# Output projection of a hybrid layer as 2x2 block products with seven multiplications, and a weight ring of three places

## The chip, the cores and the metric

The kernel runs on one core of one Trainium2 chip. The metric is the device time of one execution in microseconds (us), the median over several runs; lower is better. The profile is one execution recorded by the hardware profiler. Engines: PE is TensorE's matmuls and PEld its weight loads, DVE is VectorE, ACT is ScalarE, POOL is GpSimd, SP is SyncE, which here only issues DMA transfers. "SPq" and "ACTq" are the issuing sides of SP and ACT.

## The reference, cut to what matters

One inference step of one layer over 288 tokens (256 of a prompt, 32 of a sample), all in float32. A combined projection `u @ w_in` feeds an RWKV-7 branch (a), a sparse attention (b), a memory attention (m) and three gates. What the change touches comes behind the branches:

```python
mixed = (gates[:, :, 0] * (o_a @ lw['p_a']) + gates[:, :, 1] * (o_b @ lw['p_b'])
         + gates[:, :, 2] * (o_m @ lw['p_m']))
h = x + mixed @ lw['w_o']                      # (288 x 2048) @ (2048 x 2048)
h = h + _hier_moe(_rmsnorm(h, lw['g_ffn']), lw)
```

The product with `w_o`, with the residual `x`, gives `h`; a router and a mixture of 16 experts follow, of which each token uses two.

## The kernel before, in words

Every engine has its own program, written out by hand in the order in which it runs; semaphores join them. Tokens lie along the free axis: a tile of activations is 128 features by 288 tokens, and 16 such tiles make the 2048 features.

**The weight ring.** All large weights up to the experts reach the PE through a ring of `RING = 4` places of 128 x 4096 float32 (2 MB) in on-chip memory. SP loads 80 strips, numbered 0 to 79, each in two DMAs of 1 MB (L454), into place `n % RING`. Before strip `n` is issued, SP waits in `strip()` until the PE has used up strip `n - RING`; the first `RING` strips need no wait. SP's queue is in order. A wide strip is 256 output columns, that is two units of 16 matmuls each on the PE, each unit 128 features by 288 tokens. Strips 0 to 23 are columns of `w_in` and `w_mem_kv` (`front()`), 24 to 35 the RWKV columns, 36 to 67 four strips for each of eight pairs of heads (gates, `p_b` beside `p_m`), 68 to 71 `p_a`, and 72 to 79 `w_o`. Strip 4 is narrow: 96 columns and 32 columns, for one unit only (unit 8). On the PE, units run in the order of their numbers: strip 0 feeds units 0 and 1, strip 1 units 2 and 3, strip 2 units 4 and 5, strip 3 units 6 and 7, strip 4 unit 8, strip 5 units 10 and 11. From unit 10 on they are cut into quarters (`fill`, L783) and put between the steps of the sparse attention. The PE waits for the whole strip before the first matmul of it.

**What else moves at the start.** After unit 3 the PE multiplies out a bias table; DVE copies it to `brow`, and POOL writes it 128 times over into DRAM (`dram_bias`, in the trace `bias_rows`), eight source partitions of 2,560 bytes to 128 places each, 2.5 MB in one DMA (L627). DVE waits for its end (`brow_out`) before it starts on the attention's scores (L1771 and L1775).

**The output projection.** `p_a` is multiplied in 16 tiles (L1098); DVE adds each to the mixed tokens `MX` (L2048, L2050). Then PE, ACT and DVE meet at a barrier (`phase_end`, `phase_wait`), for which SP waits too. For each of 16 tiles `m` of `h` the PE does 16 matmuls of a 128x128 piece of `w_o` with 288 columns of `MX` (L1131), then three transposes of the residual `x` into a bank (L1138, `res_mm`), then the router's work for tile `m - 1` (L1112, L1120, L1122). ACT copies the transposed residual out (L1590, `xts`), and DVE forms `h = 0.5 * bank + xTs` (L2066, `h_tile`). The residual is fetched from DRAM by two DMAs for each 512 features, which ACT issues behind the barrier (`x_chunk`, L1573 and L1574); the first chunk is awaited by the first residual transpose (`xr_in`). Behind the barrier SP also issues two of the first nine expert weights (`slot_fill`), which go through L536.

**The experts.** Nine places of 2 MB (`MS`) hold expert weights, four of them the ring's; SP refills each as the PE frees it.

A float32 matmul stands in the trace as two PE instructions ("passes"), each with a weight load of its own; a transpose stands as one.

Of the kernel before, what the change touches and what calls it, by code (L numbers as in the profile page):

```python
# [56 lines left out]

RING = 4
STRIP = 256

K_ID, K_BLK, K_ONE, K_M2, K_ID64, K_M1T, K_LV = 0, 128, 256, 384, 512, 576, 640
# [52 lines left out]
def build(nc, a, o):  # L114

    ctx = ExitStack()
    with ctx:
# [133 lines left out]
        def g0_tile(n):  # L251
# [6 lines left out]
        MS = (cut(SC, 4608, 4096), cut(Z_t, 8192, 4096), cut(Z_t, 0, 4096), cut(Z_t, 4096, 4096),  # L258
              *(cut(ring[s], 0, 4096) for s in range(4)), cut(SC, 0, 4096))
        NSLOT = len(MS)  # L260
# [13 lines left out]
        xTs = cut(Z_t, 12800, 2, T)  # L274
        hTt = cut(Z_t, 13376, 2, T)
        wr = cut(Z_t, 14336, KC, LOGITS)
# [23 lines left out]
        sel = cut(SC, 11328, 3, P)  # L300
        gB = (CON[:, K_M2:K_M2 + 512], Z_t[:, 15424:15936], ring[2][:, 0:1024])
        gB2 = ring[2][:, 1024:1536]

# [122 lines left out]
        def _(sp):  # L426
# [125 lines left out]
            for k in range(4, 8):  # L552
                sp.wait_ge(*freed(R_END - RING + k - 4))
                slot_fill(k)
            sp.wait_ge(s("wo_mm"), KC)
            slot_fill(8)

# [180 lines left out]
        def _(pe):  # L738
# [229 lines left out]
            for j in range(PAIRS):  # L968
# [9 lines left out]
                def four_mms(u, k):  # L978
                    q, kind, t = UNITS[u]
                    b = bank[u % 2]  # L980
                    if k == 0:
                        unit_waits(u, q)
                    g = kind[0] == "g"
                    last = KC if g else 8
                    k0, z0 = (0, Z_Q) if kind == "pb" else (8, Z_MQ)
                    for c in range(4 * k, 4 * k + 4):
                        if g:
                            ins = mm(b[:, 0:T], rslot[q][:, c, P * t:P * t + P], uT[:, c, :], start=c == 0, stop=c == last - 1)  # L988
                        else:
                            ins = mm(b[:, 0:T], rslot[q][:, k0 + c, P * t:P * t + P], Z[:, z0 + c, :], start=c == 0, stop=c == last - 1)  # L990
                    if 4 * k + 4 == last:
                        ins.then_inc(s("mg_mm"), 1)
# [98 lines left out]
            for q in range(4):  # L1091
                pe.wait_ge(*slot_full(R_PA + q))
                wv = cut(ring[q], 0, 8, 512)
                for t in range(4):
# [11 lines left out]
            def router(m):  # L1106

                pe.wait_ge(s("h_tile"), m + 1)
                if m == 0:
                    pe.wait_ge(s("wr_g"), 1)  # L1110
                h = hTt[:, m % 2, :]
                mm(bank[2][0:LOGITS, 0:T], wr[:, m, :], h, start=m == 0, stop=m == KC - 1)  # L1112
# [11 lines left out]

            for m in range(KC):
                if m % 2 == 0:
                    pe.wait_ge(*slot_full(R_WO + m // 2))
                if m >= 2:
                    pe.wait_ge(s("h_tile"), m - 1)
                for c in range(KC):  # L1130
                    ins = mm(bank[m % 2][:, 0:T], rslot[(m // 2) % 4][:, c, P * (m % 2):P * (m % 2) + P], MX[:, c, :], start=c == 0, stop=c == KC - 1)  # L1131
                ins.then_inc(s("wo_mm"), 1)
# [7 lines left out]
                if m:  # L1140
                    router(m - 1)
            router(KC - 1)
# [224 lines left out]
            pe.wait_ge(s("sq_done"), 32)  # L1367
            mm(bank[5][:, 0:1], M32, ssq[:, 2, 0:1], start=True, stop=True).then_inc(s("fin_mm"), 1)

        @block.scalar  # L1370
        def _(act):
# [212 lines left out]

            act.wait_ge(s("wr_g"), 1)
            for m in range(KC):
                act.wait_ge(s("res_mm"), m + 1)
                if m >= 2:
                    act.wait_ge(s("h_tile"), m - 1)
# [3 lines left out]
                if m % 4 == 1 and m > 4:  # L1593
                    for tt in range(2):
                        token_squares(False, 4 * tt + m // 4 - 1)
                if m == KC - 2:
                    A(dummy[:, 0:1], vec["eps"][:, 0:1], ACT.Sqrt)
            act.wait_ge(s("tail_mm"), KC)
# [67 lines left out]
        def _(dve):  # L1666
# [378 lines left out]
            for n in range(KC):  # L2045
# [3 lines left out]
                dr()  # L2049
                V.tensor_tensor(MX[:, n, :], MX[:, n, :], g0, ALU.add)  # L2050
            phase_end(dve, 1)
            phase_wait(dve, 1)
# [4 lines left out]
            dr()  # L2057
            dve.sem_inc(s("wr_g"), 1)
            V.memset(rsm, 1.0)
            V.memset(lgt, 0.0)  # L2060
            for m in range(KC):
                dve.wait_ge(s("wo_mm"), m + 1)
                dve.wait_ge(s("xts"), m + 1)
                if m >= 2:
                    dve.wait_ge(s("tail_mm"), m - 1)
                V.scalar_tensor_tensor(hTt[:, m % 2, :], bank[m % 2][:, 0:T], 0.5, xTs[:, m % 2, :], ALU.mult, ALU.add).then_inc(s("h_tile"), 1)  # L2066
                g = (m if m == KC - 1 else m - 1) // 4
                if m == KC - 1 or (m and m % 4 == 0):
                    dve.wait_ge(s("tail_mm"), 4 * g + 4)
                    for tt in range(2):  # L2070
                        V.tensor_copy(H[:, tt, 512 * g:512 * g + 512], bank[(3, 6)[tt]][:, :]).then_inc(s("tok_ev"), 1)
            V.tensor_copy(H2, bank[7][:, :]).then_inc(s("tok_ev"), 1)
# [82 lines left out]
            def out_norm(tt):  # L2155
# [4 lines left out]
                else:  # L2160
                    dve.wait_ge(s("fin_mm"), 1)
                    V.tensor_copy(rsm[:, 2:3], bank[5][:, 0:1])
# [187 lines left out]
```

## Time and profile before

| what | value |
|---|---|
| median of 3 runs | 2080.16 us (2079.96 to 2083.39) |
| span of the profiled execution | 2085.3 us |
| PE busy in it | 2014.2 us, 97% |
| DVE, ACT busy | 607.3 us, 255.4 us |
| output projection with residual and router's matmuls | 1421.8 to 1577.3 us of the span |
| experts | about 1604 us to the end |

The page gives the profiled execution's span, from the first to the last instruction; that is the time of this execution that can be set beside the runs, and it is 5.1 us above their median. Places in the program are given as microseconds from the span's start.

### The profile page before, as it was taken

Reading aid. Unit: us, or ns where it says so; the run is one execution under the profiler, and the core shown is the slowest. Engines: PE = TensorE matmul, PEld = TensorE weight load, DVE = VectorE, ACT = ScalarE, POOL = GpSimd, SP = SyncE. Lnnn points to the kernel's source line nnn. Section 1 sums busy time; section 2 is a strip of 40 time slices with the busy share of each in tenths; the row PEclk is TensorE's granted clock in tenths of the full one; section 3 lists DMA queues with packets and bytes.
Section 4 is the critical chain, followed back from the end, with each engine's and each line's share of the span. In section 5 each row is a group of like instructions: output and inputs, shape, how many; then the busy total and the mean of one; then the engine's idle time right before and its main releaser. Section 6 shows DMA issues by size and latency. Waiting matters only on the chain.

```text
span 2085.3 us, 26545 instructions
## 1 busy us (share of the span) xinstructions
PE 2014.2 (97%) x11181; PEld 1349.9 (65%) x11181; DVE 607.3 (29%) x1625; ACT 255.4 (12%) x619; POOL 63.9 (3%) x119
## 2 busy tenths in 40 slices
PE   8999999999999999999999999999996999898997
PEld 6767888777777777777777777777773333333332
DVE  3063222212122443534535435321103222121212
ACT  2221112121110010110101101000001000000002
POOL 0010000000000000000000000000000000000000
PEclk9999999999999999999999999999997999999999
DMA  9573434443234133331332314266433999999997
GB/s 301 107 218 123 137 121 156 127 135 108 85 122 157 50 126 96 113 126 42 126 118 91 126 42 141 105 222 219 156 140 131 428 426 428 428 427 427 428 422 278
DMA packets 196698, 404.45 MB, mean 194 GB/s; under 512 B 11648, under 2 KB 166112, under 8 KB 181472
## 3 DMA queue, kind: packets, MB, share of 16 engines
q1 hardware_dynamic: 187616, 379.50, 49.9%
q0 software_dynamic: 6304, 19.14, 3.4%
q10 hardware_dynamic: 2656, 4.06, 0.6%
q8 instruction: 90, 1.47, 0.3%
q14 instruction: 32, 0.26, 0.0%
HBM read 392.01 MB, written 10.67 MB: 193 GB/s over the span
## 4 chain that ended last, share of the span: by engine, by line
PE 89%; DMA 7%; DVE 1%; issue 1%; SPq 1%; DVEq 0%; another core or an unknown queue 0%; ACT 0%; ACTq 0%
PE bank L783 20%; PE bank L988 19%; PE bank L990 6%; PE bank L1218 6%; PE bank L1131 6%; PE bank L780 5%; PE bank L1251 3%; DMA Z<-in_w 3%; PE bank L1098 3%; PE bank L1268 2%; DMA ring<-in_w 2%; PE bank L1201 2%; PE bank L1039 1%; PE bank L1033 1%; DMA SC<-in_w 1%
## 5 line engine op out<-in xcount | busy, mean ns | idle before, releaser
L783 PE MATMUL bank<-uT,ring 128*128 128x288 f32 x1728 | 439.1, 410 | 0.5 <-DVE uT L1693 0.5
L988 PE MATMUL bank<-uT,ring 128*128 128x288 f32 x1536 | 406.4, 414 | 0.0
L783 PEld LDWEIGHTS bank<-uT,ring 128*128 128x128 f32 x1728 | 324.9, 191 | 91.8 <-issue 6.6
L988 PEld LDWEIGHTS bank<-uT,ring 128*128 128x128 f32 x1536 | 282.6, 190 | 79.0 <-issue 3.1
L990 PE MATMUL bank<-Z,ring 128*128 128x288 f32 x512 | 140.5, 417 | 0.0
L1131 PE MATMUL bank<-SC,ring 128*128 128x288 f32 x512 | 128.4, 409 | 1.1 <-DVEq L355 1.1
L780 PE MATMUL bank<-ring,Z 128*128 128x256 f32 x512 | 117.4, 382 | 0.0
L1131 PEld LDWEIGHTS bank<-SC,ring 128*128 128x128 f32 x512 | 96.0, 190 | 29.6 <-DVEq L355 1.6
L1218 PE MATMUL bank<-ring,Z 128*64 128x512 f32 x352 | 105.8, 630 | 8.2 <-issue 8.2
L990 PEld LDWEIGHTS bank<-Z,ring 128*128 128x128 f32 x512 | 92.7, 189 | 25.6 <-issue 1.4
L780 PEld LDWEIGHTS bank<-ring,Z 128*128 128x128 f32 x512 | 95.4, 190 | 16.1 <-issue 2.3
L1218 PE MATMUL bank<-Z 128*64 128x512 f32 x256 | 89.0, 613 | 4.1 <-issue 4.1
L1543 ACT ACTIVATE Z<-bank 128x288 f32<-128x288 f32 x48 | 19.7, 411 | 584.0 <-PE bank L988 584.0
L2243 DVE TENSOR_TENSOR uT<-uT,bank 128x512 f32<-128x512 f32 x63 | 43.3, 688 | 116.2 <-PE bank L1268 116.2
L1218 PEld LDWEIGHTS bank<-ring,Z 128*64 128x64 f32 x352 | 33.0, 145 | 56.8 <-issue 56.7
L1098 PE MATMUL bank<-Z,ring 128*128 128x288 f32 x256 | 62.3, 406 | 0.5 <-issue 0.5
L1218 PE MATMUL bank<-SC,Z 128*64 128x512 f32 x160 | 57.9, 605 | 4.1 <-issue 4.1
L1098 PEld LDWEIGHTS bank<-Z,ring 128*128 128x128 f32 x256 | 48.6, 190 | 14.3 <-issue 1.0
L1268 PE MATMUL bank<-SC 128*128 128x512 f32 (+1 forms) x168 | 56.9, 601 | 0.0
L1218 PEld LDWEIGHTS bank<-Z 128*64 128x64 f32 x256 | 27.1, 141 | 42.3 <-issue 42.3
L1706 DVE TENSOR_TENSOR SC<-SC 128x287 f32<-128x287 f32 (+1 forms) x27 | 12.4, 458 | 144.5 <-ACT SC L1418 144.2
L2066 DVE SCALAR_TENSOR_TENSOR Z<-bank,Z 128x288 f32<-128x288 f32 x16 | 7.3, 458 | 140.9 <-ACT Z L1590 118.2
(411 smaller groups left out, 1953.9 us busy)
## 6 DMA issues: line engine op xcount, KB each, us to landing
ring<-in_w_in SPq DMA_DIRECT2D x102, 1024.0 KB, 8.1
ring<-in_w SPq DMA_DIRECT2D x40, 2048.0 KB, 31.1
Z<-in_w SPq DMA_DIRECT2D x31, 2048.0 KB, 30.3
SC<-in_w SPq DMA_DIRECT2D x21, 2048.0 KB, 29.4
ring<-in_w_mem_kv SPq DMA_DIRECT2D x16, 1024.0 KB, 6.6
ring<-in_w_o SPq DMA_DIRECT2D x16, 1024.0 KB, 7.8
ring<-in_p_b SPq DMA_DIRECT2D x8, 1024.0 KB, 5.4
ring<-in_p_m SPq DMA_DIRECT2D x8, 1024.0 KB, 8.0
```

Of the source, the lines that this page charges most:

```text
L780: ins = mm(bank[t][:, 0:STRIP], muT[:, c, P * t:P * t + P], rslot[q][:, c, :], start=c == 0, stop=c == KC - 1)
L783: ins = mm(b[:, 0:T], rslot[q][:, c, P * t:P * t + P], uT[:, c, :], start=c == 0, stop=c == KC - 1)
L988: ins = mm(b[:, 0:T], rslot[q][:, c, P * t:P * t + P], uT[:, c, :], start=c == 0, stop=c == last - 1)
L990: ins = mm(b[:, 0:T], rslot[q][:, k0 + c, P * t:P * t + P], Z[:, z0 + c, :], start=c == 0, stop=c == last - 1)
L1033: ins = mm(bank[2][hs, CH * c:CH * c + CH], Gm[hs, c, 0, 0:CH], TT[hs, 0, c, :], start=True, stop=True)
L1098: ins = mm(bank[n % 2][:, 0:T], wv[:, c, P * t:P * t + P], Z[:, Z_R + c, :], start=c == 0, stop=c == 7)
L1131: ins = mm(bank[m % 2][:, 0:T], rslot[(m // 2) % 4][:, c, P * (m % 2):P * (m % 2) + P], MX[:, c, :], start=c == 0, stop=c == KC - 1)
L1201: ins = mm(bank[2 + w][sides[x], :], XG[:, 4 * q + c, sides[x]], wv[:, x, c, :], start=q == 0 and c == 0, stop=q == 3 and c == 3)
L1218: ins = mm(bank[2 + w][sides[x], :], XG[:, 8 * h + c, sides[x]], wv[x][:, c, :], start=st < 2 and c == 0, stop=st >= 2 and c == 7)
L1251: ins = mm(bank[4 + b][sides[x], :], HS[:, 2 * h + c, sides[x]], wv[x][:, c, 512 * b:512 * b + 512], start=h == 0 and c == 0, stop=h == 1 ...
L1268: ins = mm(b[p0:p0 + tn, :], GP[:, i % 2, t0:t0 + tn], Yk[:, 512 * g:512 * g + 512], start=True, stop=True)
L2243: V.tensor_tensor(h, h, bank[SCB[n]][:, :], ALU.add).then_inc(s("sc_add"), 1)
```

## The change

`w_o` is cut, strip by strip, into 2 x 2 blocks: the two halves of its 2048 rows by the two halves of a strip's 256 columns. The tokens are cut in two halves of 144. The 2 x 2 product of blocks, which takes eight block products, is done with seven and some sums (Winograd's form of Strassen's method). Each of the seven is eight matmuls of a 128x128 weight piece with 144 columns. Sums of tokens (`FS1`, `FS2`, `FS4`, and one in place in `MX`) are made once, by four DVE instructions of 144 columns for each of the last eight `p_a` tiles. Sums of weight blocks are made by DVE in place in the ring, four instructions of 8 x 128 columns a strip. Products are put together by ACT (three copies of 144 columns a strip) and DVE. The sums of tokens lie in a buffer of the size of a ring place (`FORM`), and the ring has three places in the whole program.

```diff
-RING = 4
+RING = 3
 STRIP = 256
+HT = T // 2
...
+        FORM_t = sb("FORM", KC * STRIP)
...
-                return s("wo_mm"), 2 * (n - R_WO + 1)
+                return s("st_mm"), 7 * (n - R_WO + 1)
...
-            for n in range(4):
+            for n in range(3):
                 strip(R_WO + n, halves(a["w_o"][0], n * STRIP))
             phase_wait(sp, 1)
             for k in range(2, 4):
                 slot_fill(k)
-            for n in range(4, 8):
+            for n in range(3, 8):
                 strip(R_WO + n, halves(a["w_o"][0], n * STRIP))
...
+            def wo_product(n, x, w, tokens, joined=False):
+
+                b = bank[(7 * n + (4 if joined else x)) % 2]
+                for c in range(8):
+                    ins = mm(b[:, 0:HT], w[:, c, :], tokens[:, c, :], start=c == 0 and not joined, stop=c == 7, skip_group_check=joined)
+                ins.then_inc(s("st_mm"), 1)
+
+            for n in range(8):
+                b11, b12, b21, b22 = quarters((R_WO + n) % RING)
+                pe.wait_ge(*slot_full(R_WO + n))
+                if n:
+                    pe.wait_ge(s("st_dve"), 8 * n - 1)
+                wo_product(n, 0, b11, MX[:, 0:8, LO])
+                residual(2 * n)
+                if n:
+                    pe.wait_ge(s("st_dve"), 8 * n)
+                else:
+                    pe.wait_ge(s("mx_forms"), 8)
+                wo_product(n, 1, b22, FS4)
+                pe.wait_ge(s("st_act"), 3 * n + 1)
+                wo_product(n, 2, b21, MX[:, 8:16, LO])
+                if n:
+                    router(2 * n - 2)
+                pe.wait_ge(s("st_act"), 3 * n + 2)
+                pe.wait_ge(s("st_dve"), 8 * n + 1)
+                wo_product(n, 3, b12, MX[:, 0:8, HI])
+                residual(2 * n + 1)
+                pe.wait_ge(s("st_dve"), 8 * n + 4)
+                wo_product(n, 4, b22, FS1)
+                if n:
+                    router(2 * n - 1)
+                pe.wait_ge(s("st_act"), 3 * n + 3)
+                wo_product(n, 5, b11, FS2)
+                pe.wait_ge(s("st_dve"), 8 * n + 6)
+                wo_product(n, 6, b21, MX[:, 8:16, HI], joined=True)
...
+                dve.wait_ge(*slot_full(R_WO + n))
+                V.tensor_tensor(b12, b22, b12, ALU.subtract).then_inc(s("st_dve"), 1)
+                dr()
+                dve.wait_ge(s("st_mm"), 7 * n + 1)
+                V.tensor_tensor(b11, b12, b11, ALU.add).then_inc(s("st_dve"), 1)
+                dr()
+                dve.wait_ge(s("st_mm"), 7 * n + 2)
+                V.tensor_tensor(b22, b22, b11, ALU.subtract).then_inc(s("st_dve"), 1)
+                dve.wait_ge(s("st_mm"), 7 * n + 3)
+                dve.wait_ge(s("st_act"), 3 * n + 1)
+                V.scalar_tensor_tensor(q[:, 0, LO], bank[(7 * n + 2) % 2][:, 0:HT], 0.5, q[:, 0, HI], ALU.mult, ALU.add).then_inc(s("st_dve"), 1)
+                V.tensor_tensor(b21, b11, b21, ALU.subtract).then_inc(s("st_dve"), 1)
...
+                V.tensor_tensor(q, q, xTs, ALU.add).then_inc(s("h_tile"), 2)
```

**SP's queue at the start.** The rows are SP's transfers from strip 1 to strip 6 (before) and from strip 1 to strip 5 (after); `z_mm` counts finished units, and two rows of 128x8x256 are one strip. Before:

```order
L454 DMA ring<-in_w_in 128x8x256 x2
L429 DMA SC<-in_mem_prompt 128x2x2048
L454 DMA ring<-in_w_in 128x8x256 x4
L454 DMA ring<-in_w_in 128x16x96 [waits z_mm]
L454 DMA ring<-in_w_in 128x16x32
L454 DMA ring<-in_w_in 128x8x256 [waits z_mm]
L454 DMA ring<-in_w_in 128x8x256
L454 DMA ring<-in_w_in 128x8x256 [waits z_mm]
L454 DMA ring<-in_w_in 128x8x256
```

After:

```order
L465 DMA ring<-in_w_in 128x8x256 x2
L440 DMA SC<-in_mem_prompt 128x2x2048
L465 DMA ring<-in_w_in 128x8x256 x2
L465 DMA ring<-in_w_in 128x8x256 [waits z_mm]
L465 DMA ring<-in_w_in 128x8x256
L465 DMA ring<-in_w_in 128x16x96 [waits z_mm]
L465 DMA ring<-in_w_in 128x16x32
L465 DMA ring<-in_w_in 128x8x256 [waits z_mm]
L465 DMA ring<-in_w_in 128x8x256
```

Strip 3 (the second half of the "x4" before) has moved behind the first wait for units, and each strip behind it has taken the place of its successor: the narrow strip 4 stands at the second wait, strip 5 at the third, where strip 6 stood.

**PE's queue at the start of the output projection.** `xr_in0` is the arrival of the first residual chunk, `ring_full0` that of the first `w_o` strip, `phase_done` the barrier. Before:

```order
L1131 MATMUL bank<-SC,ring 128x288 [waits ring_full0,phase_done]
L1131 MATMUL bank<-SC,ring 128x288 x15
L1138 MATMUL bank<-CON,NK 128x128 [waits xr_in0]
L1138 MATMUL bank<-CON,NK 128x128
L1138 MATMUL bank<-CON,NK 128x32
L1131 MATMUL bank<-SC,ring 128x288 x16
```

After:

```order
L1151 MATMUL bank<-SC,ring 128x144 [waits ring_full0,phase_done]
L1151 MATMUL bank<-SC,ring 128x144 x7
L1144 MATMUL bank<-CON,NK 128x128 [waits xr_in0]
L1144 MATMUL bank<-CON,NK 128x128
L1144 MATMUL bank<-CON,NK 128x32
L1151 MATMUL bank<-FORM,ring 128x144 [waits mx_forms]
L1151 MATMUL bank<-FORM,ring 128x144 x7
L1151 MATMUL bank<-SC,ring 128x144 [waits st_act]
```

The wait for the residual chunk stood behind 16 matmuls of 288 columns and now stands behind 8 of 144.

## Rows read from the trace of the kernel before

**Rows 1.** The page: the chain that ended last, by engine.

```profile
PE 89%; DMA 7%; DVE 1%; issue 1%; SPq 1%; DVEq 0%; another core or an unknown queue 0%; ACT 0%; ACTq 0%
```

**Rows 2.** Busy time by stretch: output projection, then experts.

```profile
core 0: us, PE busy (x) PEld busy (x) DVE busy (x) ACT busy (x) POOL busy (x), PEclk, DMA share, GB/s
1421.80:1577.30 155.50, 154.46 (x656) 109.80 (x656) 11.85 (x26) 12.40 (x30) 2.19 (x3) 1.00 0.47 163
...
1616.00:2064.00 448.00, 423.74 (x1871) 158.65 (x1871) 86.78 (x174) 34.60 (x60) 6.69 (x7) 0.98 1.01 424
```

**Rows 3.** PE's timeline at the projection's start: start us, us, engine, line, what, [idle before].

```profile
1421.81 8.03 PE L1131 MATMUL bank<-SC,ring 128*128 128x288 f32 x32 [1.12 <-DVEq L355]
1430.85 0.61 PE L1138 MATMUL bank<-CON,NK 128*128 128x128 f32 x3 [1.01 <-DMA NK<-in_x_sample]
1431.39 8.03 PE L1131 MATMUL bank<-SC,ring 128*128 128x288 f32 x32
1439.26 0.56 PE L1138 MATMUL bank<-CON,NK 128*128 128x128 f32 x3
...
1441.04 2.21 PE L1131 MATMUL bank<-SC,ring 128*128 128x288 f32 x8
```

**Rows 4.** The page's group of the `p_a` matmuls: busy us, mean ns.

```profile
L1098 PE MATMUL bank<-Z,ring 128*128 128x288 f32 x256 | 62.3, 406 | 0.5 <-issue 0.5
```

**Rows 5.** Sixteen transposes of 128 columns on PE's timeline.

```profile
74.56 1.91 PE L800 MATMUL bank<-CON,SC 128*128 128x128 f32 x16
```

**Rows 6.** Loads of weights of the same line: duration ns min/median/max.

```profile
L800 PEld LDWEIGHTS bank<-CON,SC x32: 139/140/142, 57.2 to 76.1; 128*128 128x128 f32 x32
```

**Rows 7.** DVE groups by shape: busy us, mean ns.

```profile
L2050 DVE TENSOR_TENSOR SC<-SC,Z 128x288 f32<-128x288 f32 x16 | 7.3, 458 | 1.5
...
L1716 DVE TENSOR_TENSOR SC<-VEC,SC 128x1 f32<-128x1 f32 x26 | 4.2, 160 | 1.9
...
L2184 DVE SCALAR_TENSOR_TENSOR uT<-uT,Z,ring 128x1024 f32<-128x1024 f32 x2 | 2.6, 1285 | 0.3 <-issue 0.2
```

**Rows 8.** Ring transfers issued from 40 to 42 us: time to landing.

```profile
DMA to landing us min/median/max: 8.2/8.6/9.0
```

**Rows 9.** Ring transfers issued from 56 to 57 us: first and last issue, landing.

```profile
L454 SPq DMA_DIRECT2D ring<-in_w_in x2: 368/476/583, 56.2 to 56.6; - x2
...
DMA to landing us min/median/max: 5.2/11.6/18.1
```

**Rows 10.** The same from 74.5 to 76 us.

```profile
L454 SPq DMA_DIRECT2D ring<-in_w_in x2: 368/2591/4814, 74.8 to 75.2; - x2
...
DMA to landing us min/median/max: 9.7/27.1/44.5
```

**Rows 11.** POOL's bias table transfer: first and last issue.

```profile
L627 POOL DMA_DIRECT2D bias_rows<-NK x1: 1087/1087/1087, 58.5 to 58.5; - x1
...
DMA to landing us min/median/max: 54.9/54.9/54.9
```

**Rows 12.** ACT's timeline where unit 8 ends.

```profile
99.79 0.41 ACT L1418 ACTIVATE Z<-bank 80x288 f32<-80x288 f32 x1 [7.35 <-PE bank L783]
```

**Rows 13.** Busy time by stretch, columns as in rows 2, around the first scores.

```profile
113.00:115.00 2.00, 0.00 (x0) 0.00 (x0) 1.20 (x3) 0.40 (x1) 1.26 (x3) 0.98 1.02 324
115.00:121.70 6.70, 6.65 (x16) 3.24 (x18) 3.14 (x7) 2.00 (x6) 6.70 (x14) 0.50 1.06 289
```

**Rows 14.** Ring transfers issued from 738 to 742 us (pair loop): landing.

```profile
DMA to landing us min/median/max: 5.4/9.3/11.9
```

**Rows 15.** The chain in order of time: start us, us, what.

```profile
759.30 7.96 PE bank L988 x32
...
1895.24 7.02 PE bank L1218 x32
...
1917.56 4.14 issue
1921.69 9.89 PE bank L1218 x32
```

More of the change, by code:

```diff
@@ L258, in build @@
         MS = (cut(SC, 4608, 4096), cut(Z_t, 8192, 4096), cut(Z_t, 0, 4096), cut(Z_t, 4096, 4096),
-              *(cut(ring[s], 0, 4096) for s in range(4)), cut(SC, 0, 4096))
+              *(cut(ring[s], 0, 4096) for s in (2, 0, 1)), cut(FORM_t, 0, 4096), cut(SC, 0, 4096))
         NSLOT = len(MS)
@@ L274, in build, with quarters @@
         xTs = cut(Z_t, 12800, 2, T)
-        hTt = cut(Z_t, 13376, 2, T)
+        hq = [cut(SC, 10240 + 2 * T * x, 2, T) for x in range(2)]
+        LO, HI = slice(0, HT), slice(HT, T)
+        FS1, FS2, FS4 = (cut(FORM_t, 8 * HT * x, 8, HT) for x in range(3))
+        def quarters(sl):
+            w = rslot[sl]
+            return w[:, 0:8, 0:P], w[:, 0:8, P:2 * P], w[:, 8:16, 0:P], w[:, 8:16, P:2 * P]
         wr = cut(Z_t, 14336, KC, LOGITS)
@@ L300, in build @@
         sel = cut(SC, 11328, 3, P)
-        gB = (CON[:, K_M2:K_M2 + 512], Z_t[:, 15424:15936], ring[2][:, 0:1024])
-        gB2 = ring[2][:, 1024:1536]
+        gB = (CON[:, K_M2:K_M2 + 512], Z_t[:, 15424:15936], ring[1][:, 0:1024])
+        gB2 = ring[1][:, 1024:1536]
         u2T = cut(Z_t, 0, KC, T)
@@ L549, in _ @@
                 slot_fill(k)
-            for n in range(4, 8):
+            for n in range(3, 8):
                 strip(R_WO + n, halves(a["w_o"][0], n * STRIP))
-            for k in range(4, 8):
+            for k in range(4, 7):
                 sp.wait_ge(*freed(R_END - RING + k - 4))
                 slot_fill(k)
-            sp.wait_ge(s("wo_mm"), KC)
-            slot_fill(8)
+            for k in range(7, 9):
+                slot_fill(k)
             def gains():
@@ L1092, in _ @@
                 pe.wait_ge(*slot_full(R_PA + q))
-                wv = cut(ring[q], 0, 8, 512)
+                wv = cut(ring[(R_PA + q) % RING], 0, 8, 512)
                 for t in range(4):
@@ L1123, in router, with residual @@
                 ins.then_inc(s("tail_mm"), 1)
[L1125 to L1132, printed above, removed]
+            def residual(m):
                 g = m // 4
@@ L1367, in _ @@
             pe.wait_ge(s("sq_done"), 32)
-            mm(bank[5][:, 0:1], M32, ssq[:, 2, 0:1], start=True, stop=True).then_inc(s("fin_mm"), 1)
+            mm(bank[5][:, 0:1], M32, ssq[:, 2, 0:1], start=True, stop=True).then_inc(s("rt_mm"), 1)
         @block.scalar
@@ L1583, in token_squares, with residual @@
                 A(junkq, H[:, tt, 512 * g:512 * g + 512] if tt < 2 else H2, ACT.Square, accum_out=ssq[:, tt, g:g + 1]).then_inc(s("sq_done"), 1)
-            act.wait_ge(s("wr_g"), 1)
-            for m in range(KC):
+            act.wait_ge(s("mx_forms"), 9)
+            def residual(m):
                 act.wait_ge(s("res_mm"), m + 1)
                 if m >= 2:
-                    act.wait_ge(s("h_tile"), m - 1)
+                    act.wait_ge(s("h_tile"), m // 2 * 2)
                 A(xTs[:, m % 2, :], bank[4 + m % 2][:, 0:T], ACT.Copy).then_inc(s("xts"), 1)
@@ L1592, in _ @@
                     x_chunk(m // 4 + 2)
-                if m % 4 == 1 and m > 4:
+            for n in range(8):
+                q = hq[n % 2]
+                if n >= 2:
+                    act.wait_ge(s("tail_mm"), 2 * n - 2)
+                act.wait_ge(s("st_mm"), 7 * n + 1)
+                A(q[:, 0, HI], bank[7 * n % 2][:, 0:HT], ACT.Copy, scale=0.5).then_inc(s("st_act"), 1)
+                residual(2 * n)
+                act.wait_ge(s("st_mm"), 7 * n + 2)
+                A(q[:, 1, LO], bank[(7 * n + 1) % 2][:, 0:HT], ACT.Copy, scale=0.5).then_inc(s("st_act"), 1)
+                act.wait_ge(s("st_mm"), 7 * n + 4)
+                A(q[:, 1, HI], bank[(7 * n + 3) % 2][:, 0:HT], ACT.Copy, scale=0.5).then_inc(s("st_act"), 1)
+                residual(2 * n + 1)
+                if n >= 3 and n % 2:
                     for tt in range(2):
-                        token_squares(False, 4 * tt + m // 4 - 1)
-                if m == KC - 2:
-                    A(dummy[:, 0:1], vec["eps"][:, 0:1], ACT.Sqrt)
+                        token_squares(False, 4 * tt + (n - 3) // 2)
+            A(dummy[:, 0:1], vec["eps"][:, 0:1], ACT.Sqrt)
             act.wait_ge(s("tail_mm"), KC)
@@ L2057, in _, with token_rows @@
             dr()
-            dve.sem_inc(s("wr_g"), 1)
+            dve.sem_inc(s("mx_forms"), 1)
             V.memset(rsm, 1.0)
             V.memset(lgt, 0.0)
[L2061 to L2071, printed above, removed]
+            def token_rows(g):
+                dve.wait_ge(s("tail_mm"), 4 * g + 4)
+                for tt in range(2):
+                    V.tensor_copy(H[:, tt, 512 * g:512 * g + 512], bank[(3, 6)[tt]][:, :]).then_inc(s("tok_ev"), 1)
```

47 lines of the change are left out of this document (40 added, 7 removed).

## Prediction

> **What bounds the kernel now.** I read the chain that ended last first: PE holds 89% of it [rows 1], so a microsecond of PE time, or of PE waiting, is a microsecond of the result, unless the stage behind it has slack. The busy times by stretch say where that could be. The projection's stretch is 155.5 us long with PE busy for 154.5 of it, at full clock, and the DMA engines less than half busy. The experts' stretch runs at a DMA share of 1.01 and 424 GB/s [rows 2]: it is bound by its 2 MB weight transfers, and those start when the PE frees the first expert place. It has no slack at its front, so whatever shifts its start shifts the end by as much. Between the start and the projection the waits of the PE are few; that makes every one that the ring of three adds count. So three places are priced: the projection, its start, and the ring everywhere else.
>
> **The projection, pass by pass.** Before, it has 16 x 16 matmuls of two passes, 512; after, 8 x 7 x 8 x 2 = 896 of half the columns. A pass of 288 columns takes 62.3 / 256 = 0.243 us [rows 4]. No row has 144 columns. Sixteen transposes with 128-column weights and 128 moving columns take 1.91 us [rows 5]; without the last one's own 0.27 us, fifteen steps of 0.109 us, the least that a step with a full weight load takes here. A straight line between 128 and 288 columns gives 0.1225 us at 144; the bounds are 0.109 and, if a pass costs as much as before, 0.243. I take 0.1225, because 144 lies next to 128. Seven products are then 7 x 16 x 0.1225 = 13.7 us a strip.
>
> Residual and router stay: from 1439.26 to 1441.04 us, 1.8 us a tile [rows 3], twice a strip. A run of matmuls that restarts behind them loses 0.1 us (8.03 us for 32 passes against 31 x 0.243 + 0.41 [rows 3, 4]); four restarts a strip, 0.4 us. Sum: 13.7 + 3.6 + 0.4 = 17.7 us a strip, against 2 x 9.65 = 19.3 (1431.39 to 1441.04 [rows 3]). The gain is 1.6 us a strip.
>
> **The sums on DVE.** One element takes 0.16 us and 288 take 0.46 [rows 7], so 144 take 0.31 and 576 some 0.76; 1,024 take 1.29 [rows 7]. A strip's work is 4 x 1.29 + 3 x 0.31 + 2 x 0.46 + 0.76, some 7.8 us and 0.7 for the copies of tokens that were there before: half of 17.7. On the path it would be only where a product waits for a sum. Walked through: the fifth product needs the third weight sum and the third product's evacuation, done 7 us into the strip, and starts at 10; the seventh needs the fifth's evacuation, 0.7 us, and has the sixth product, 2 us, as cover; the second needs the former strip's last evacuation, 0.5 us, and has the first product. I price these at nothing. If a handover lacked its cover, it would cost about a weight sum, 1.3 us; three a strip, 31 us in all. The extra token sums are hidden under the 3.9 us of a `p_a` tile, but for the last tile's: four steps of 0.31 with drains, 1.6 us on the way to the barrier.
>
> **The projection's start.** The first product now ends 2 us behind the barrier, not 7.9, and the first residual transpose still waits for its chunk, which came at 1430.85, nine us behind the barrier [rows 3]. The barrier's 1.6 us vanish in this wait, as the chunk shared the DMA engines with a `w_o` strip issued before the barrier; I let it land at the same moment (at worst 1.6 us later). So the second product starts where the second tile started, at 1431.4, and 5.5 us of PE idleness stand where one us did. After an idle 4.1 us in the experts' stage, 32 passes took 9.89 us where 7.02 is usual [rows 15]: 2.9 us to the clock. I take that (nothing at least). From 1431.4: 6 products 11.8, one residual and restarts 0.7, seven strips 123.9, the last sums 1.5, the last two routers 2.6, the clock 2.9: the end is at 1574.8 in place of 1577.3 [rows 2]. **The projection brings 2.5 us, at best 6 to 8.**
>
> **The ring of three.** Each strip is issued when the strip three places ahead is used up, so in time it takes the slot of its successor. Almost everywhere that is harmless: a strip's landing takes 8 to 12 us, and it gets two strips' time on PE. The tightest place in the pair loop is the first strip of the next pair, issued where its successor was, from 738 us on; it and its neighbour would land within 12 us [rows 14], and the pair's first merge matmul stands at 759.3 [rows 15].
>
> Not harmless is the start. POOL's bias transfer is issued at 58.5 and takes 54.9 us, to 113.4 [rows 11]. Strip 5 was issued at 56.2 and landed within 18.1 us [rows 9], because most of it was through; strip 6 was issued at 74.8, and its second half took 44.5 us, until 119.7 [rows 10]. Nothing waited for it, since PE came to strip 6 later. After the change these slots hold other strips. The narrow strip 4 goes at 56.2; it took 9 us elsewhere [rows 8], so it lands by about 65, and if its tail is caught, it has until unit 8 starts, 32 passes ahead of 99.4, at 91.6. **Strip 5 goes at 74.8 and lands at 119.7, and PE needs it when unit 8 ends, at 99.4** (ACT's copy of it starts at 99.79 [rows 12], and its last pass runs 0.41 us [rows 4]). PE's program is in order: it stands for 20.3 us.
>
> Some comes back. Before, PE waited 2.1 us at 113 for the scores, which DVE could not start until the bias transfer was over, and then ran 6.7 us at half clock [rows 13], 3.35 us lost. Afterwards that transfer is over when PE gets there. The half clock behind a standstill stays, of which I take 3.0. So the shift is 20.3 - 2.1 - 3.35 + 3.0 = 17.9 us; bounds 14.9 (no clock loss) and 20.3 (nothing comes back).
>
> The Trainium skill gives for a transfer about 2.0 us and its bytes at 436 GB/s (DMA: Bandwidth & Descriptors, "Anatomy of one DMA"). By that rule strip 5's 2 MB would land about 7 us after issue, an estimate, PE would not wait, and the whole would be the 2.5 us gained in the projection. The 44.5 us of rows 10, taken by 1 MB beside another queue's transfer, speak against it here.
>
> **Sum.** 17.9 - 2.5 = +15.4 us. The working is on the profiled execution, whose span of 2085.3 us is 5.1 above the median; I put the difference on the median: 2080.2 + 15.4 = **2095.6 us**.
>
> **The rivals.**
> *No standstill at the start.* If strip 5 lands before 99.4, the change does what it says: 2080.2 - 2.5 = 2077.7, and about 2072 with the start of the projection also cheaper. For it: most ring transfers land in 8 to 9 us [rows 8]. Against: the one row for this very slot, 44.5 us. It decides at a landing 24.6 us after issue. 13%.
> *The standstill is taken up later.* If a stage between 125 us and the projection waits for something other than PE, part of the 17.9 us disappears and the result lies within 4 us of before. Against: PE's share of the chain. 6%.
> *Weight loads become the bound.* Loads double in number per column streamed. If they don't run beside one another, a pass takes a whole load. With the 0.14 us of rows 6 that is 896 x 0.018 = 16 us more, 2111. Against: these same loads follow each other in 0.109 us [rows 5, 6]. 6%. The Trainium skill (Perfetto Trace Analysis, "Identifying the Most-Contended Engine") takes the summed time of weight loads as the measure of PE's room; by it 896 loads would leave less room than 512 did. Rows 5 and 6 show loads overlapping, so that sum overstates it here.
> *Sums on the path.* Three uncovered handovers a strip, 31 us, 2127. Against: the covers above. 5%.
> The forecast keeps 70%.
>
> **Range and chances.** A measurement of this kernel can tell about 0.2%, 4 us, from no change. Faster: the first rival, 0.13; same: the second, 0.06; slower: the rest, 0.81. The forecast's own bounds are 2080.2 + 14.9 - 8 = 2087 and 2080.2 + 20.3 + 1.6 = 2102. Of the other cases, the nearest on either side are partial ones: a landing a few us earlier, or restarts at all seven products (24 x 0.1 = 2.4 us). The range is 2085 to 2105.
>
> **What the profile will show.** Right: PE idle from 99.4 to about 119.7 before L783 with a ring transfer as releaser; matmuls of 144 columns 0.12 us apart; some 5 us before the first residual transpose; strips of 17.7 us; the experts' stretch as long as before. Wrong: no wait at 99; products apart by 0.14 us or more; a DVE sum as releaser inside a strip; PE waits in the pair loop for the ring.

## The result and the profile after

The changed kernel takes **2106.03 us** (median of 4 runs, 2102.24 to 2107.51) against 2081.77 (2079.96 to 2084.95) for the kernel before on the same chip: a ratio of 1.0117, 95% interval 1.0100 to 1.0133, or 24 us slower. The forecast was +15.4 us: the sign and the place were right, the size was not.

Read from top to bottom, the profile shows where the time is. First the page of the changed kernel: the totals and the granted clock in 40 slices (PEclk, in tenths of full speed).

```profile
span 2105.0 us, 27527 instructions
PE 2010.9 (96%) x11565; PEld 1371.5 (65%) x11565; DVE 667.3 (32%) x1721; ACT 262.0 (12%) x643; POOL 63.7 (3%) x119
PEclk9989999999899999999999999998997999999999
```

The totals alone say little: PE is busy 3 us less than before and the span is 20 us longer. PEclk has an 8 in the third slice, in the eleventh and in the 28th, where the projection begins; the kernel before has a 9 in all three. The chain that ended last, in order of time (start us, us, what), names two transfers in the part before the experts:

```profile
74.56 43.26 DMA ring<-in_w_in
117.86 7.15 PE bank L794 x16
...
1444.00 9.04 DMA NK<-in_x_sample
```

The first is the second half of strip 5, issued at 74.56 and landed 43.3 us later, as its slot did before [rows 10]. The second is the last part of the residual's first chunk, the 64 KB of the sample's tokens. PE's timeline at the projection (start us, us, engine, line, operation, in brackets the idle time before it) shows what the chunk costs:

```profile
1439.80 1.13 PE L1110 MATMUL bank<-Z,ring 128*128 128x288 f32 x4
1443.52 2.90 PE L1151 MATMUL bank<-SC,ring 128*128 128x144 f32 x16 [2.59 <-DVEq L366]
1453.09 0.93 PE L1144 MATMUL bank<-CON,NK 128*128 128x128 f32 x3 [6.67 <-DMA NK<-in_x_sample]
1453.95 4.21 PE L1151 MATMUL bank<-FORM,ring 128*128 128x144 f32 x16
1457.95 4.39 PE L1151 MATMUL bank<-SC,ring 128*128 128x144 f32 x32
...
1597.28 0.41 PE L1134 MATMUL bank<-CON,SC 128*32 128x128 f32 x2
```

`p_a` ends at 1440.9, the projection at 1597.7: 156.8 us, where the kernel before needs 156.6, from 1420.7 to 1577.3 [rows 2, 3]. Sixteen passes at 1453.95 took 4.21 us, twice what they take elsewhere. Busy time by stretch (columns as in rows 2) tells why, and that it doesn't last:

```profile
103.60:117.80 14.20, 0.00 (x0) 0.00 (x0) 0.00 (x0) 0.00 (x0) 4.80 (x10) 0.50 0.71 166
104.00:110.00 6.00, 0.00 (x0) 0.00 (x0) 0.00 (x0) 0.00 (x0) 0.00 (x0) 0.50 0.51 60
564.50:574.40 9.90, 9.90 (x32) 7.90 (x33) 0.00 (x0) 2.00 (x4) 0.00 (x0) 0.50 0.01 2
1453.10:1458.50 5.40, 5.40 (x22) 5.00 (x23) 0.30 (x1) 0.70 (x2) 0.00 (x0) 0.50 1.03 404
1468.65:1486.54 17.89, 17.89 (x132) 15.50 (x131) 7.31 (x10) 1.69 (x5) 0.00 (x0) 1.00 0.47 151
1636.00:2084.00 448.00, 425.62 (x1869) 158.98 (x1868) 86.93 (x174) 34.59 (x60) 6.68 (x7) 0.97 1.01 424
```

A full strip (1468.65 to 1486.54) takes 17.89 us, all of it PE busy at full clock, with DVE busy for 7.31. The experts' stretch runs at 424 GB/s as before [rows 2]. So of the span's 20 us nothing arises in full strips or in the experts. What is lost is lost at strip 5, in a stretch at half clock at 564 us, where the change touches nothing, and at the projection's start, where the gain of seven strips is used up. While PE stands for strip 5 (104 to 110 us) the DMA engines are busy for half of their time and move 60 GB/s, against 424 in the experts: the strip is late though their total rate is not used up.

### The profile page after: what moved, and what is told of

Read it like the earlier page. It is cut to its first block, busy times and chain, and to the rows that moved or that the text cites. A ratio compares the mean times of both kernels' runs of the same rounds, so it can differ in the third digit from the quotient of the medians.

```text
span 2105.0 us, 27527 instructions
## 1 busy us (share of the span) xinstructions
PE 2010.9 (96%) x11565; PEld 1371.5 (65%) x11565; DVE 667.3 (32%) x1721; ACT 262.0 (12%) x643; POOL 63.7 (3%) x119
## 4 chain that ended last, share of the span: by engine, by line
PE 88%; DMA 9%; DVE 1%; issue 1%; DVEq 0%; ACT 0%; SPq 0%; ACTq 0%
PE bank L794 19%; PE bank L1000 19%; PE bank L1002 6%; PE bank L1151 6%; PE bank L1259 5%; PE bank L791 5%; PE bank L1292 3%; PE bank L1110 3%; PE bank L1309 3%; DMA SC<-in_w 3%; PE bank L1242 2%; DMA Z<-in_w 2%; DMA ring<-in_w_in 2%; DMA ring<-in_w 1%; PE bank L1045 1%; PE bank L1051 1%
## 5 line engine op out<-in xcount | busy, mean ns | idle before, releaser
L794 PE MATMUL bank<-uT,ring 128*128 128x288 f32 x1728 | 443.6, 413 | 19.3 <-DMA ring<-in_w_in 18.7
L1259 PE MATMUL bank<-ring,Z 128*64 128x512 f32 x256 | 92.8, 628 | 8.3 <-issue 8.3
L1151 PE MATMUL bank<-SC,ring 128*128 128x144 f32 x512 | 68.5, 290 | 2.6 <-DVEq L366 2.6
L1151 PEld LDWEIGHTS bank<-SC,ring 128*128 128x128 f32 x512 | 65.2, 192 | 4.4 <-DVEq L366 3.0
L1110 PE MATMUL bank<-Z,ring 128*128 128x288 f32 x256 | 62.3, 407 | 0.5 <-issue 0.5
L1760 DVE TENSOR_TENSOR SC<-SC 128x287 f32<-128x287 f32 (+1 forms) x27 | 12.4, 458 | 149.1 <-ACT SC L1459 148.8
L1259 PEld LDWEIGHTS bank<-ring,Z 128*64 128x64 f32 x256 | 27.8, 145 | 48.4 <-issue 48.4
L1151 PE MATMUL bank<-FORM,ring 128*128 128x144 f32 x384 | 55.2, 299 | 0.0
```

The costliest lines, as they stand in the source:

```text
L1110: ins = mm(bank[n % 2][:, 0:T], wv[:, c, P * t:P * t + P], Z[:, Z_R + c, :], start=c == 0, stop=c == 7)
L1151: ins = mm(b[:, 0:HT], w[:, c, :], tokens[:, c, :], start=c == 0 and not joined, stop=c == 7, skip_group_check=joined)
L1259: ins = mm(bank[2 + w][sides[x], :], XG[:, 8 * h + c, sides[x]], wv[x][:, c, :], start=st < 2 and c == 0, stop=st >= 2 and c == 7)
```

## The experiments

All ratios are to runs of the kernel before on the same chip, with 95% intervals. The medians of that kernel are 2081.8 to 2082.9 us on the chips used, so medians from different chips can be set beside each other to about 1 us.

| kernel | median us | ratio |
|---|---|---|
| ring3_only | 2101.58 | 1.0093 (1.0076 to 1.0110) |
| four_until_pa | 2084.18 | 1.0009 (0.9999 to 1.0019) |
| late_residual | 2096.27 | 1.0063 (1.0044 to 1.0082) |
| four_and_late | 2079.98 | 0.9979 (0.9966 to 0.9992) |
| small_bias | 2081.74 | 0.9999 (0.9989 to 1.0009) |
| after_again | 2106.44 | 1.0120 (1.0103 to 1.0137) |
| three_chunk | 2097.66 | 1.0078 (1.0061 to 1.0095) |
| three_late_chunk | 2093.43 | 1.0049 (1.0032 to 1.0065) |
| four_late_chunk | 2070.70 | 0.9948 (0.9931 to 0.9965) |
| more_dve | 2071.71 | 0.9953 (0.9937 to 0.9970) |

**ring3_only: the ring without the projection.** The kernel before, with

```diff
-RING = 4
+RING = 3
...
+        FORM_t = sb("FORM", KC * STRIP)
...
-              *(cut(ring[s], 0, 4096) for s in range(4)), cut(SC, 0, 4096))
+              *(cut(ring[s], 0, 4096) for s in (2, 0, 1)), cut(FORM_t, 0, 4096), cut(SC, 0, 4096))
...
```

> The projection stays as it was (16 tiles of 16 matmuls); only the ring has three places, and the spare place is given to the expert weights. Theory A (the loss is made by the ring at the start: strip 5 behind POOL's bias transfer, and the half-clock stretches behind the standstill, and the projection is worth nothing either way): the shift before the projection is that of the changed kernel's trace, 20 us, so about 2081.8 + 20 = 2102 us. As the prediction had it (ring +17.9 us): 2099.7. Rival B (the ring costs little, the loss is made in the projection): 2082 to 2086.

Measured: 2101.58 us, 18.9 us more than before (15.8 to 22.9). PE's waits from 95 to 130 us (line waited for, total, times, longest) hold the strip, and its timeline shows the old projection's start untouched:

```profile
PE bank L784 <- DMA ring<-in_w_in: 19.6, 1, 19.6
```

```profile
1433.65 2.83 PE L1100 MATMUL bank<-Z,ring 128*128 128x288 f32 x11
1437.61 8.03 PE L1133 MATMUL bank<-SC,ring 128*128 128x288 f32 x32 [1.13 <-DVEq L356]
1446.25 0.61 PE L1140 MATMUL bank<-CON,NK 128*128 128x128 f32 x3 [0.61 <-DMA NK<-in_x_sample]
```

So most of the loss is the ring's, as theory A and the prediction had it; rival B falls. What is missing to 2106.2 (the mean of the changed kernel's two medians, here and in after_again), 4.6 us, is the projection's by the medians.

**four_until_pa: the place given back for as long as it is free.** `FORM` holds nothing until `p_a`, so it can be a fourth ring place for strips 0 to 67.

```diff
+        rplace = [cut(t_, 0, KC, STRIP) for t_ in (*ring, FORM_t)]
...
+        def place(n):
...
+            return n % 4 if n < R_PA else n % RING
...
-                sl = n % RING
-                if n >= RING:
-                    sp.wait_ge(*freed(n - RING))
+                sl = place(n)
+                if former(n) is not None:
+                    sp.wait_ge(*freed(former(n)))
...
```

> The changed kernel, but the place that is kept for the token sums serves as a fourth ring place until the strips of p_a; the seven products stay. Theory A: no wait for a strip at 99 us, no long half-clock stretch at 561 us, and the projection alone is left: 0 by the changed kernel's trace (shift 20.25 us where it starts, 20.4 where it ends), 2082 us; by the prediction's -2.5 us, 2079.3. Rival B (sums and handovers in the projection cost the time): 2090 or more. Rival C (three places also cost something at p_a and w_o): 2084 to 2088.

Measured: 2084.18 us, 22 us less than the changed kernel and within 0.2% of before. The wait at 99 us is gone. Rival B falls. The time lies at the lower end of rival C's range, but the trace speaks against C: PE waits for no strip, and `p_a` ends at 1418.3 us. The projection still brings nothing (157.3 us from `p_a`'s end to its own end), and its timeline has the wait for the chunk again:

```profile
1420.86 2.23 PE L1161 MATMUL bank<-SC,ring 128*128 128x144 f32 x16 [2.58 <-DVEq L375]
1431.14 0.93 PE L1154 MATMUL bank<-CON,NK 128*128 128x128 f32 x3 [8.05 <-DMA NK<-in_x_sample]
1432.00 4.21 PE L1161 MATMUL bank<-FORM,ring 128*128 128x144 f32 x16
```

**late_residual and four_and_late: the wait moved behind five products.** The first two residual tiles of strip 0 go behind its fifth product, on PE and on ACT; in the first kernel with three places, in the second with the four of above.

```diff
                 wo_product(n, 0, b11, MX[:, 0:8, LO])
-                residual(2 * n)
+                if n:
+                    residual(2 * n)
...
                 wo_product(n, 4, b22, FS1)
                 if n:
                     router(2 * n - 1)
+                else:
+                    residual(0)
+                    residual(1)
...
```

> The changed kernel with the first two residual tiles moved behind the fifth product of strip 0, so that PE doesn't stand 6.7 us for their chunk. Theory A2 (the projection's gain was eaten by this wait and by the 13.7 us at half clock behind it): strip 0 goes from 25 us to about 18, 7 us less, about 2099 us. If only the wait goes and the clock stays low: 3 to 4 us less. Rival (the sums on DVE set the pace of strip 0 anyway, or the clock falls for the barrier's wait and not for this one): 2104 to 2106.

> Both edits: four places until p_a, first residuals behind the fifth product. If the two costs are separate and add: 2082 - 7 = 2075 us, 7 us faster than before. If the standstill at the start only moves to another stage: over 2085.

Measured: 2096.27 and 2079.98 us, 9.9 and 4.2 us less than without the edit. The mean of the two is the 7 expected, but neither hits it, and four_and_late misses its 2075. In the traces the edit is worth about the same in both: from `p_a`'s end to the projection's end it is 153.1 and 153.2 us, against 156.8 above and 157.3 in four_until_pa. The timeline of late_residual shows that the wait is shorter and not gone: five products later PE still stands 4 us for the same chunk.

```profile
1447.22 2.12 PE L1151 MATMUL bank<-FORM,ring 128*128 128x144 f32 x16
1453.36 1.79 PE L1144 MATMUL bank<-CON,NK 128*128 128x128 f32 x6 [4.02 <-DMA NK<-in_x_sample]
```

**small_bias: why strip 5 is late.**

```diff
-            pload(dram_bias, brow[0:H_B, :].unsqueeze(1).to_broadcast([H_B, P, BW]), "brow_out")
+            pload(dram_bias[0:1], brow[0:1, :].unsqueeze(1).to_broadcast([1, P, BW]), "brow_out")
...
-                src = bass.AP(tensor=dram_bias.tensor, offset=h * P * BW + 128, ap=[[BW - 1, TS], [1, LS]])
+                src = bass.AP(tensor=dram_bias.tensor, offset=128, ap=[[BW - 1, TS], [1, LS]])
```

> The changed kernel, three places and seven products as they are; POOL writes the bias table of one head only (an eighth of the 2.5 MB) and all heads read that one, so seven heads' bias is left out of the result. Theory A (strip 5 is late because it shares the DMA engines with this transfer): strip 5, issued at 74.6, lands in 8 to 9 us like other ring transfers, PE doesn't stand at 99 us, and the time is that of four places until p_a, 2084 us, or up to 2 us less. Rival (strip 5 is late because its place comes free too late, whatever else is transferred): PE stands for most of 19 us, 2100 or more.

Measured: 2081.74 us, 24 us under the changed kernel and the same as before. Strip 5's two DMAs, issued from 73.5 us on, landed thus, and PE's longest wait from 60 to 140 us is 0.3 us. The second row is POOL's, which by then loads the table back in pieces:

```profile
DMA to landing us min/median/max: 5.9/9.1/12.4
```

```profile
71.15 7.65 POOL L638 DMA_DIRECT2D Z<-bias_rows  x15 [13.29 <-DMA bias_rows<-NK]
```

The slot is the same. The smaller bias transfer was over at 71 us, before strip 5 was issued, and the strip took 12.4 us beside POOL's loads in place of 43.3. That the place comes free late does no harm by itself. Not all of the 24 us is this wait: with the table written early, PE waits at most 0.3 us for the scores, which took 2.1 us in the kernel before, and `p_a` ends at 1412.0 us, sooner than in any other run here.

**after_again and before_again: how much of a difference is one execution.** Both kernels once more, unedited.

> The changed kernel once more, for a second profile. The first shows 13.7 us at half clock from 561 us, where two kernels with three places and the same shift show 3.4 us. If the long stretch belongs to one execution: 3.4 us here, a span some 5 us under 2105.0, and a median of 2100 to 2104. If it belongs to this kernel: about 13.7 us again and 2106.

> The kernel before once more, for a second profile: its first profiled span, 2085.3, lies 5 us above the median of its runs. If that execution was a long one: a span of 2078 to 2081, with the difference in one place (the half-clock stretch at 115 us, 6.8 us in the first profile, is the candidate, worth at most 3.4). If not: 2085 again.

Measured: 2106.44 us with a span of 2104.9; the kernel before took 2084.39 in its one run, with a span of 2082.6. Of the changed kernel's expectation one half came true: the stretch at 564 us is at full clock this time (the row below, against 0.50 above). The other failed: the span is not 5 us shorter, it is the same, and the median lies above the expected 2100 to 2104. The kernel before came out between its two expected spans.

```profile
564.50:574.40 9.90, 9.90 (x60) 8.45 (x60) 0.00 (x0) 2.14 (x4) 0.00 (x0) 1.00 0.01 2
```

What was saved there was lost again at the projection, where the chunk landed 3.3 us later against the end of `p_a`:

```profile
1435.73 1.13 PE L1110 MATMUL bank<-Z,ring 128*128 128x288 f32 x4
1439.46 2.23 PE L1151 MATMUL bank<-SC,ring 128*128 128x144 f32 x16 [2.59 <-DVEq L366]
1452.28 0.93 PE L1144 MATMUL bank<-CON,NK 128*128 128x128 f32 x3 [10.60 <-DMA NK<-in_x_sample]
...
1597.00 0.41 PE L1134 MATMUL bank<-CON,SC 128*32 128x128 f32 x2
```

From `p_a`'s end to the projection's end it is 160.5 us here, 3.9 more than before's 156.6. The second profile of the kernel before has `p_a` end at 1418.15, 2.5 us sooner than the first, and the same wait for the chunk:

```profile
1419.28 8.03 PE L1131 MATMUL bank<-SC,ring 128*128 128x288 f32 x32 [1.13 <-DVEq L355]
1428.09 0.61 PE L1138 MATMUL bank<-CON,NK 128*128 128x128 f32 x3 [0.78 <-DMA NK<-in_x_sample]
```

**three_chunk, three_late_chunk, four_late_chunk: why the chunk is late.** At the barrier SP issues two expert transfers of 2 MB while ACT issues the chunks. One wait puts the chunks first:

```diff
             phase_wait(sp, 1)
+            sp.wait_ge(xr_in[1], 64)
             for k in range(2, 4):
                 slot_fill(k)
```

> The changed kernel with one edit: SP issues the two expert transfers at the barrier only when the residual's chunks have landed; three places, residuals where the change has them. Theory A2 (PE's wait behind the first product is as long as the chunk takes to land, and the chunk is slow because 4 MB of expert weights share the DMA engines with it): it lands 7 to 8 us behind its issue as in the kernel before, not 9 to 12, PE waits 5 to 6 us, as the prediction had it, not 6.7 to 10.6, and the time is 2 to 5 us under that of the changed kernel: 2101 to 2104. Rival (the chunk's landing does not depend on them): 2106.

> The changed kernel with both edits at the projection's start and the three places kept: what is left of the loss is the ring. By the four places' worth in the two pairs measured (2106.2 - 2084.2 = 22.0; 2096.3 - 2080.0 = 16.3): 2070.7 + 16 to 22 = 2087 to 2093, slower than before although the projection is 10 us shorter. Rival (the standstill at 99 us costs nothing once PE's later wait is gone): 2071 to 2075.

> Four places until p_a, first residuals behind the fifth product, and SP issues the two expert transfers of this place only when the first two chunks of the residual have landed, so that they don't share the DMA engines. Theory A2: the chunk lands some 5 us sooner, the 4.2 us wait and the 6.8 us at half clock behind it go: 2080 - 4.2 - 3.4 = 2072 to 2075 us, if the expert transfers, now later, still land before they are needed. Rival (the chunk is late for another reason): 2080, no change; the transfers' delay reaches the experts: 2080 to 2085.

Measured: 2097.66, 2093.43 and 2070.70 us. The issue rows of the first chunk's two DMAs (what, KB each, median us to landing), first of before_again, then of the changed kernel, of after_again and of three_chunk:

```profile
NK<-in_x_prompt ACTq DMA_DIRECT2D x1, 512.0 KB, 7.3
NK<-in_x_sample ACTq DMA_DIRECT2D x1, 64.0 KB, 8.3
```

```profile
NK<-in_x_prompt ACTq DMA_DIRECT2D x1, 512.0 KB, 7.7
NK<-in_x_sample ACTq DMA_DIRECT2D x1, 64.0 KB, 9.0
```

```profile
NK<-in_x_prompt ACTq DMA_DIRECT2D x1, 512.0 KB, 7.4
NK<-in_x_sample ACTq DMA_DIRECT2D x1, 64.0 KB, 12.3
```

```profile
NK<-in_x_prompt ACTq DMA_DIRECT2D x1, 512.0 KB, 7.1
NK<-in_x_sample ACTq DMA_DIRECT2D x1, 64.0 KB, 7.2
```

So it is not the bulk of the chunk that is late. Its 512 KB take 7.1 to 7.7 us in all four (at most 9.4 in the other kernels); the 64 KB behind them, issued 0.5 us later, are what PE waits for. In the four kernels in which SP waits (these three and more_dve) the 64 KB took 7.1 to 7.2 us, in the six executions with the change and without SP's wait 9.0 to 13.7.

In three_chunk PE waits 5.4 us, just what the prediction had taken, and the projection takes 154.7 us from `p_a`'s end (1433.5) to 1588.25, against the predicted 154.1:

```profile
1429.71 3.80 PE L1111 MATMUL bank<-Z,ring 128*128 128x288 f32 x15
1436.10 2.23 PE L1152 MATMUL bank<-SC,ring 128*128 128x144 f32 x16 [2.58 <-DVEq L366]
1443.68 0.93 PE L1145 MATMUL bank<-CON,NK 128*128 128x128 f32 x3 [5.36 <-DMA NK<-in_x_sample]
1444.54 4.21 PE L1152 MATMUL bank<-FORM,ring 128*128 128x144 f32 x16
...
1587.84 0.41 PE L1135 MATMUL bank<-CON,SC 128*32 128x128 f32 x2
```

Its rival, that the landing doesn't depend on the expert transfers, falls. The time itself came out below the expected 2101 to 2104, and not all of the 8.5 us gained against 2106.2 is the edit's: `p_a` ends 3.4 and 7.4 us sooner here than in the two profiles of the changed kernel, before the edit can act. The projection is 2.1 and 5.8 us shorter than in these, about the 2 to 5 expected. With the residual late as well there is no wait for the chunk left, and no half clock; the timeline and the stretch of four_late_chunk:

```profile
1413.73 0.65 PE L1121 MATMUL bank<-Z,ring 128*128 128x288 f32 x2
1416.97 2.23 PE L1162 MATMUL bank<-SC,ring 128*128 128x144 f32 x16 [2.58 <-DVEq L375]
...
1424.91 2.12 PE L1162 MATMUL bank<-FORM,ring 128*128 128x144 f32 x16
1426.87 1.10 PE L1155 MATMUL bank<-CON,NK 128*128 128x128 f32 x6
...
1560.55 0.41 PE L1145 MATMUL bank<-CON,SC 128*32 128x128 f32 x2
```

```profile
1413.00:1435.00 22.00, 19.42 (x148) 18.17 (x147) 11.55 (x22) 2.39 (x7) 0.00 (x0) 1.00 0.75 262
```

From `p_a`'s end at 1414.4 to 1561.0 it is 146.6 us, 10 less than before. four_late_chunk, at 2070.70 us (2070.24 to 2071.09), is faster than both kernels, by 0.5% than the one before, and 1.3 us under its expected 2072 to 2075. three_late_chunk has the same projection with three places and takes 2093.43, just above its expected 2087 to 2093: that pair puts the ring at 22.7 us.

**more_dve: are the sums off the path?** four_late_chunk with four additions of 512 elements, whose sums nobody uses, in each of the first seven strips:

```diff
+                def more():
...
+                    if n == 7:
+                        return
+                    c2 = CON[:, 0:256].unsqueeze(1).to_broadcast([P, 2, 256])
+                    V.tensor_tensor(FORM_t[:, 3456:3968].rearrange("p (a n) -> p a n", a=2), c2, c2, ALU.add)
...
                 V.tensor_tensor(b12, b22, b12, ALU.subtract).then_inc(s("st_dve"), 1)
+                more()
...
```

> The version with four places, late residuals and the chunk ahead of the expert transfers, with DVE given four more additions of 512 elements in each of the first seven strips (28 in all, some 0.7 us each, their sums unused; 19 us of DVE). Theory A (the sums of the seven products are off the path in every full strip): 2070.7, no change within 0.2%. Rival (DVE's sums are on the path): up to 19 us more, 2080 to 2090.

Measured: 2071.71 us, 1 us more and its ratio lies inside the other's interval. In a strip from 1450.0 to 1467.6 us DVE is busy for 9.56 us, 2.2 more than above, and PE for all of it:

```profile
1450.00:1467.60 17.60, 17.60 (x130) 15.21 (x129) 9.56 (x15) 1.69 (x5) 0.00 (x0) 1.00 0.38 120
```

## Why the prediction was right in sign and wrong in size

**The standstill at strip 5 was right.** Predicted: issue at 74.8, landing at 119.7, PE idle for 20.3 us. The two profiles of the changed kernel have its second half issued at 74.6 and 74.8, landed 43.3 and 43.9 us later, and PE idle for 18.7 and 19.4. The shift up to the end of `p_a`, predicted as 17.9, is 18.7 us between the second profiles of the two kernels (1436.86 against 1418.15); the medians of ring3_only give 18.9, and the other three pairs with three and four places 22.0, 16.3 and 22.7. Over all profiles but small_bias, `p_a` ends at 1433.5 to 1440.9 us in six executions with three places (mean 1437.0) and at 1414.4 to 1420.7 in six with four (mean 1417.5), 19.5 us apart. The cause was right too: small_bias takes seven eighths of the bias transfer away and with them the wait. The rule that the prediction weighed from the Trainium skill (DMA: Bandwidth & Descriptors, "Anatomy of one DMA") is given there for transfers that GpSimd issues; for this strip, which SP issues, it gave 7 us, an estimate. The strip took 12.4 us behind the smaller bias transfer and 43.3 beside the whole one, so the trace does not agree.

**The ring elsewhere was right.** PE has no wait for a strip between 125 us and the projection in the changed kernel, and with three places p_a and w_o cost nothing that shows: `p_a`'s 256 passes take 62.3 us as before [rows 4].

**The products were right.** A full strip was predicted as 17.7 us and takes 17.89, 1.3 us more over seven strips. The passes follow each other in 0.1225 us, as reckoned (16 of them from 1424.91 to 1426.87 in four_late_chunk). Weight loads are not the bound: PEld's time adds up to 15.50 us of a strip while the passes follow each other without a gap. Nor are the sums: PE is busy all through the strip, in more_dve too. Both rivals fall.

**The projection's start was wrong; this is the step that failed.** The prediction said that "the barrier's 1.6 us vanish in this wait" and let the chunk "land at the same moment (at worst 1.6 us later)". The chunk is issued behind the barrier, so the barrier's 1.5 us (2.59 against 1.12 [rows 3]) come in front of it and vanish nowhere. And it does not take the same time: its last 64 KB share the DMA engines with 4 MB of expert weights, issued by SP in the same microsecond. In the kernel before, SP is held up with these: its two issues, behind those of a strip, took 2.39 us together, in the changed kernel 0.88. These are SP's own rows of before_again and of the changed kernel:

```profile
1419.25 2.39 SPq L536 DMA_DIRECT2D Z<-in_w  x2
```

```profile
1443.49 0.88 SPq L547 DMA_DIRECT2D Z<-in_w  x2
```

So less of the expert weights stood beside the chunk before; that this is what made the difference between the two kernels is argued, but that the expert transfers delay the chunk is shown by three_chunk. The chunk came 12.2 and 15.4 us behind `p_a`'s end, not 10.2. PE waited 6.7 and 10.6 us, not 5.5. The clock's price was nearly right: 2.9 predicted, 3.4 in the first profile (0.67 in the first product, 0.37 in the residual, 2.09 and 0.31 in the products behind, each against the same work at full clock). Together the projection is worth +0.2 and +3.9 us in the two profiles, and +4.6 by the medians (2106.2 against ring3_only's 2101.6), where -2.5 was forecast. Without the expert transfers beside the chunk the same reckoning held to 0.6 us, 154.7 against 154.1 in three_chunk. That is partly luck: there the chunk is issued 1.5 us later behind `p_a` and its last part lands 1.1 us faster than in before_again (7.2 against 8.3), so that it comes 10.2 us behind `p_a`'s end, as in the kernel before.

The Trainium skill has a rule that bears on this step (DMA: Bandwidth & Descriptors, "Queues, rings and completion order"): each DMA engine takes turns between the queues that have work for it. Here the last 64 KB of the chunk, on ACT's queue, landed in 9.0 and 12.3 us in the changed kernel beside SP's two expert transfers and in 7.2 without these, which agrees in direction; how the turns fall no run here shows.

**The sum.** +24.3 was measured, +15.4 predicted. By the medians, of the 8.9 us between them 7.1 are the projection (4.6 against -2.5), 1.0 the ring (18.9 against 17.9), and the rest lies within the spread of the runs of before. The two profiles put 2.7 and 6.4 us to the projection (156.8 and 160.5 against the predicted 154.1); what is missing there lies before `p_a`'s end, which differs from execution to execution. The upper bound of the forecast, worked out with a chunk "at worst 1.6 us later", was too low for the same reason.

**What stays open.** Why the chunk landed in 9.0 us in one execution of the changed kernel and in 12.3 in another, with the same transfers beside it, and why in late_residual it came later still, 16.7 us behind `p_a`'s end. Why the same 64 KB landed in 8.3 us in before_again, with the expert transfers beside them too, is not shown either. And the ring's worth of 16 to 23 us by pairs of medians spreads as `p_a`'s end does in the profiles, 1433.5 to 1440.9 with three places and 1414.4 to 1420.7 with four; part of that is stretches at half clock that stand in some executions and not in others (from 561 us on 13.7 us in the changed kernel, 3.4 in after_again, none in three_chunk), and what decides it is open.

## What to carry to other kernels

A place in a ring that was taken away cost here where one transfer was slow beside another queue's, not where the strips were regular: look for the slowest landing in the trace of before and ask whose turn that slot will be. A buffer that holds nothing for most of the program can serve the ring until it is needed; that alone gave back the 22 us. And when the work in front of a load is made shorter, the load is not at its old moment less nothing: count it from its issue, with every transfer that is issued beside it, look which part of it lands last, however small, and give the one that is needed first the engines first.

## What the runs showed of the hardware

The same instructions ran at half clock in one execution and at full clock in another: 32 passes at 564.5 to 574.4 us in the first profile of the changed kernel, 60 in the second, with the same one wait of PE near it in both (1.0 us, for ACT). The 9.9 us at half clock are worth 5 us, and `p_a` ended 4.1 us sooner in the second execution, about as much as the projection's loss. A single pair of profiles would have put that down to the change; a second profile of each kernel took it out of the account.
